# Own-token products turned by transposes, with the two halves added by VectorE

## What was changed

A join of the six products becomes two transposes of 128x128 blocks, into a half of bank 7 (two units fill the bank). After each second unit VectorE adds the two parts with one reduction, 128x256 from 128x512, straight into the tile that `finish` reads or overwrites. TensorE waits with the first transpose of each pair until VectorE has taken the pair before it out of the bank; ScalarE's `finish` waits for VectorE's reduction of the fourth unit instead of TensorE's join. In each engine's stream the new work stands where the join stands in STEPS: `b-1 join-q-1 own-q-2 scan-0 join-q-2 f-2 own-q-3 b-2 join-q-3 own-zH-0 scan-1 join-zH-0 f-3` is a stretch of that list. ScalarE's copy of `ps[7]` to `silu_in` or `qr` goes away.

```diff
--- before.py
+++ after.py
@@ -132,6 +132,8 @@
 GATES = ("f", "b")
 PACKED = [n for n, (m, u) in enumerate(UNITS) if m not in GATES]
 SCAN = D // UC
+FOLDED = ("hq", "q", "zH", "zA", "gA", "gH")
+FOLD = units_of(*FOLDED)
 PLAIN = [n for n, (m, u) in enumerate(UNITS) if m in ("i", "v") or (m, u) in OUT_WHOLE]
 SPLIT = [n for n, (m, u) in enumerate(UNITS) if m in ("f", "b", "k") or ((m, u) in OWN and m != "mod")]
 FIRST_TAIL = SPLIT.index(UNITS.index(TAIL[0]))
@@ -310,7 +312,7 @@
         hi_ready, lo_ready = sem("hi_ready"), sem("lo_ready")
         plain_used, gacc_ready = sem("plain_used"), sem("gacc_ready")
         prod_ready, prod_copied = sem("prod_ready"), sem("prod_copied")
-        joined, own_free = sem("joined"), sem("own_free")
+        joined, own_free, folded = sem("joined"), sem("own_free"), sem("folded")
         dve_chain, act_chain, pool_chain = sem("dve_chain"), sem("act_chain"), sem("pool_chain")
         sig_c, sc_ready, mod_final = sem("sig_c"), sem("sc_ready"), sem("mod_final")
         ssx_ready, rrx_ready = sem("ssx_ready"), sem("rrx_ready")
@@ -389,6 +391,11 @@
 
             eng.wait_ge(joined, OWN.index((what, 3)) + 1)
 
+        def fold_half(what, u):
+
+            at = 2 * P * (FOLD.index((what, u)) % 2)
+            return ps[7][:, at:at + 2 * P]
+
         def half_columns(i):
             return slice(i * HO // 2, (i + 1) * HO // 2)
 
@@ -513,8 +520,17 @@
                                   c["sel"], start=True, stop=True)
                     last.then_inc(joined, 1)
                     return
-                elif u == 0 and what != "wo":
+                elif what == "wbh" and u == 0:
                     pe.wait_ge(own_free, FINISHED.index(what))
+                elif what in FOLDED and u % 2 == 0:
+                    pe.wait_ge(folded, FOLD.index((what, u)) // 2)
+                if what in FOLDED:
+                    half = fold_half(what, u)
+                    for cb in range(2):
+                        last = nc.tensor.transpose(half[:, cb * P:(cb + 1) * P], prod[:, o % 2, cb * P:(cb + 1) * P],
+                                                   ident)
+                    last.then_inc(joined, 1)
+                    return
 
                 dst = ps[2 if what == "wo" else 7]
                 for cb in range(2):
@@ -990,19 +1006,13 @@
 
             def finish(what):
 
-                own_wait(act, what)
+                act.wait_ge(folded, FOLD.index((what, 3)) // 2 + 1)
                 if what == "q":
-                    f(qr[:], ps[7], ACT.Copy)
-                    f(qsq[:], ps[7], ACT.Square).then_inc(own_free, 1)
+                    f(qsq[:], qr[:], ACT.Square).then_inc(own_free, 1)
                 elif what in ("gA", "gH"):
-                    f(zg[what][:], ps[7], ACT.Sigmoid).then_inc(own_free, 1)
+                    f(zg[what][:], zg[what][:], ACT.Sigmoid).then_inc(own_free, 1)
                 else:
-                    if what != "hq":
-
-                        act.wait_ge(silu_ready, ("hq", "zH", "zA").index(what))
-                    f(silu_in[:], ps[7], ACT.Copy)
-                    link(f((hq if what == "hq" else zg[what])[:], ps[7], ACT.Sigmoid))
-                    act.sem_inc(zsig_ready, 1)
+                    f((hq if what == "hq" else zg[what])[:], silu_in[:], ACT.Sigmoid).then_inc(zsig_ready, 1)
                     act.sem_inc(own_free, 1)
 
             def halves(ap, l, which):
@@ -1367,6 +1377,14 @@
             def maps(ap):
                 return ap.rearrange("p (g d) -> p g d", d=DH)
 
+            def fold(what, u):
+
+                dve.wait_ge(joined, OWN.index((what, u)) + 1)
+                dst = qr if what == "q" else silu_in if what in ("hq", "zH", "zA") else zg[what]
+                parts = ps[7].rearrange("p (cb a t) -> p cb t a", a=2, t=TOK)
+                v.tensor_reduce(dst[:, half_columns(u // 2)].rearrange("p (cb t) -> p cb t", t=TOK), parts, AX.X,
+                                ALU.add).then_inc(folded, 1)
+
             def finish(what):
 
                 dve.wait_ge(zsig_ready, ("hq", "zH", "zA").index(what) + 1)
@@ -1426,10 +1444,11 @@
                         decays_b(*at)
                 elif what == "own":
                     next_lo(*at)
-                elif what == "join" and at[1] == 3:
-                    if at[0] in ("hq", "zH", "zA"):
+                elif what == "join" and at[1] % 2 == 1:
+                    fold(*at)
+                    if at[1] == 3 and at[0] in ("hq", "zH", "zA"):
                         finish(at[0])
-                    if at[0] == "hq":
+                    if at == ["hq", 3]:
                         decays_b(0)
                 elif what == "k":
                     key_squares(*at)
```

## The computation

```python
q_l = _apply_rope(_qk_heads(h @ _cols(W, "attn_q"), q_norm_gain[l]), cos, sin) * q_scale
o_a = _diff_attention(q_l, jnp.concatenate([k_c, k_l], axis=3), ...)
q_h = jax.nn.silu(h @ _cols(W, "hgrn_q"))
f_l = _log_forget(h @ _cols(W, "hgrn_f_fwd"), lb_f)
b_l = _log_forget(h @ _cols(W, "hgrn_f_bwd"), lb_b)
o_h, o_hc = _hgrn2_bidir(q_h, f_l, b_l, v_hl, ...)
ya = (_rms(o_attn, subln_g) * (1.0 - lam_init)) * jax.nn.silu(h @ _cols(W, "attn_z"))
yh = _rms(o_hgrn, hgrn_g) * jax.nn.silu(h @ _cols(W, "hgrn_z"))
g_a, g_h = jnp.split(jax.nn.sigmoid(h @ _cols(W, "merge_gate")), 2, axis=-1)
x = x + gate * ((g_a * (ya @ w_ba) + g_h * (yh @ w_bh)) @ w_o)
```

## Baseline

| | before |
|---|---|
| time, median of 3 runs | 506.08 us (505.7 to 506.74) |
| span of the profiled core (core 5) | 501.5 us |
| spans of the eight cores | 491.8 to 501.5 us |
| TensorE matmul busy | 478.0 us (95%) |
| VectorE busy | 298.7 us (60%) |
| ScalarE busy | 227.1 us (45%) |
| GpSimd busy | 70.2 us (14%) |
| share of TensorE in the chain that ended last | 87% |
| window 100 to 130 us: TensorE, VectorE, ScalarE busy | 30.00, 21.81, 13.87 us |
| window 220 to 250 us: the same | 30.00, 17.62, 10.79 us |

### Profiler output for the unedited kernel

How to read it: one execution, slowest core, us unless ns; L and a number is a source line. 1 busy time by engine, 2 the same in 40 slices (tenths; PEclk the granted TensorE clock), 3 DMA queues, 4 the chain that set the end, 5 groups by cost and what they waited for, 6 DMA issues and landing times.

```text
span 501.5 us, 8688 instructions; the slowest of 8 cores (491.8 to 501.5 us)
## 1 busy us (share of the span) xinstructions
PE 478.0 (95%) x3170; PEld 415.8 (83%) x3170; DVE 298.7 (60%) x474; ACT 227.1 (45%) x337; POOL 70.2 (14%) x80
## 2 busy tenths in 40 slices
PE   0999799899999999999999999999999999999997
PEld 0454489799898898989999999997777998889997
DVE  1245785985867798787385757565675200357581
ACT  3544736544532654444264544266555300447340
POOL 0100200000000000000569672333000000000000
PEclk9999999999999999999999999999999759999999
DMA  8989467554454334545304040400044089338800
GB/s 241 332 280 253 155 209 235 186 169 145 157 172 158 127 126 144 193 169 207 130 3 169 0 169 2 169 1 1 6 164 167 1 250 341 112 157 275 312 2 22
DMA packets 12745, 76.60 MB, mean 153 GB/s; under 512 B 1376, under 2 KB 1952, under 8 KB 5024
## 3 DMA queue, kind: packets, MB, share of 16 engines
q1 hardware_dynamic: 12704, 76.05, 44.9%
HBM read 75.79 MB, written 0.26 MB: 152 GB/s over the span
## 4 chain that ended last, share of the span: by engine, by line
PE 87%; ACT 3%; DVE 3%; DMA 3%; issue 3%; POOL 0%; SPq 0%; ACTq 0%; DVEq 0%; POOLq 0%
PE PS L455 16%; PE PS L456 15%; PE PS L457 15%; PE PS L483 4%; PE PS L470 4%; PE PS L471 4%; PE PS L536 4%; PE PS L550 3%; PE PS L522 2%; PE PS L605 2%; PE PS L724 2%; DMA wraw<-w_units 2%; PE PS L604 2%; PE PS L796 2%; PE PS L797 2%
## 5 line engine op out<-in xcount | busy, mean ns | idle before, releaser
L1226 DVE TENSOR_TENSOR wsplit<-wraw,wsplit 128x2048 fp32r<-128x2048 f32 (+1 forms) x44 | 85.0, 1942 | 34.5 <-ACT wsplit L893 33.3
L893 ACT ACTIVATE wsplit<-wraw 128x2048 fp32r<-128x2048 f32 (+1 forms) x44 | 70.5, 1605 | 9.2 <-DMA wraw<-w_units 8.3
L455 PE MATMUL PS<-hT,wsplit 128*128 128x512 f32 (+1 forms) x192 | 69.8, 364 | 1.4 <-DVE hT L1267 1.3
L456 PE MATMUL PS<-hT,wsplit 128*128 128x512 f32 (+1 forms) x192 | 68.1, 354 | 0.0
L457 PE MATMUL PS<-hT,wsplit 128*128 128x512 f32 (+1 forms) x192 | 68.1, 354 | 0.0
L455 PE MATMUL PS<-wsplit,hT 128*128 128x256 f32 x192 | 55.3, 288 | 0.0
L457 PE MATMUL PS<-wsplit,hT 128*128 128x256 f32 x192 | 54.3, 283 | 0.0
L456 PE MATMUL PS<-wsplit,hT 128*128 128x256 f32 x192 | 54.3, 283 | 0.0
L470 PE MATMUL PS<-wsplit,hown 128*128 128x256 f32 x192 | 47.2, 285 | 1.8 <-POOL hown L1620 1.6
L471 PE MATMUL PS<-wsplit,hown 128*128 128x256 f32 x192 | 46.2, 280 | 0.0
L455 PEld LDWEIGHTS PS<-hT,wsplit 128*128 128x128 f32 x192 | 36.3, 189 | 7.9 <-issue 3.2
(11 more groups left out here) (252 smaller groups left out, 990.2 us busy)
## 6 DMA issues: line engine op xcount, KB each, us to landing
wraw<-w_units SPq DMA_DIRECT2D x47, 1024.0 KB, 6.5
wraw<-w_f SPq DMA_DIRECT2D x8, 512.0 KB, 3.9
wraw<-w_b SPq DMA_DIRECT2D x8, 512.0 KB, 3.6
xt<-tokens SPq DMA_DIRECT2D x3, 1024.0 KB, 11.9
wraw_more<-w_units SPq DMA_DIRECT2D x3, 1024.0 KB, 10.0
wraw_scan<-w_units SPq DMA_DIRECT2D x3, 1024.0 KB, 6.9
wraw_exp<-w_units SPq DMA_DIRECT2D x3, 1024.0 KB, 8.4
wraw_key<-w_units SPq DMA_DIRECT2D x2, 1024.0 KB, 12.3
```

The costliest lines, as they stand in the source:

```text
L455: mm(dst, xh, yh, start=first, stop=False)
L456: mm(dst, xh, yl, start=False, stop=False)
L893: f(split_buffer(m)[:, 0, :, 0:w], raw_unit(n), ACT.Copy).then_inc(hi_ready, 1)
L1226: v.tensor_tensor(s[:, 1, :, 0:w], raw_unit(n), s[:, 0, :, 0:w].bitcast(F32), ALU.subtract).then_inc(lo_ready, 1)
```

## On the chip

Change in run time: +13.1%.

The kernel after the change takes 571.3 us, the median of the runs on the same chip as 505.9 us for the kernel before. The ratio is 1.131 (95% interval 1.127 to 1.134): slower by 65 us.

What follows compares the result with a forecast made beforehand. TensorE was taken to set the pace, busy 30.00 of 30 us from 100 to 130 us. 4 x 6.1 + 3 x 7.2 + 3.5 = 49.5 us, less 3.7 saved, net 45.8: 550 us, range 541 to 556.

Steps and rivals of the forecast that it cites:

- The direction and the main cause: Whole kernel: slower, chance 0.96, because TensorE and ScalarE wait for VectorE's reductions standing behind a head's decays.
- four of 6.1 us: Joins of q, zH, zA, gA: TensorE waits some 6.1 us each for a reduction behind VectorE's decays.
- three of 7.2 us: After the fourth units of q, zH, zA: ScalarE's finish waits for the reduction, delaying its copy to prod, 7.2 us each.
- one delay of 3.5 us: First unit of q: the reduction begins only at about 93.4 us, so ScalarE's copy comes some 3.5 us later.
- the last term of the sum: Net cost of 45.8 us: a little less if a stalled TensorE eases other waits or its clock, giving 550 us.
- The saving of the transposes: TensorE's joins: 0.22 us saved each, at most 5.4 us for 24; 3.7 us counted for 17 outside the stalls.
- eight stalls: Four waits at q, zH, zA, gA, three after fourth units of q, zH, zA, one at q's first unit: 49.5 us.
- The named way to the other side: VectorE, idle 8 of 30 us, takes the reductions in time; the saving stands, about 501 us; chance of faster 0.03.

## Review

### Why the prediction was wrong

**The direction and the main cause were right.** Predicted was that the new waits of TensorE, and of ScalarE, for a reduction that VectorE does only behind a head's decays would cost far more than the transposes save. These waits, with a lower clock of TensorE behind each, are the cause of the 65 us: with the reduction issued ahead of the split and the decays, and nothing else changed, the kernel took 500.3 us and not 571.3. VectorE and ScalarE take their instructions in the order written, so ScalarE's copy to `prod` stood 8.01 us behind a finish that waited for the reduction. The Trainium skill says the same of them in "TensorE: Matmul & The Clock Gate", section "Architectural detail: the array is 16× 32×32, not 1× 128×128" ("ACT/DVE are strict FIFO"), and the trace agrees.

**The waits were sized slightly too short.** Predicted were four of 6.1 us, three of 7.2 us and one delay of 3.5 us, 49.5 us. Measured were waits of 6.4 to 6.8 us, 7.5 us, and 5.8 us at the first unit of q, together 54.4 us; about 2 us of the last had been there before. So the cost added was some 52 us, 3 us over the term of the sum. Two of the terms don't follow from the durations named with them. The 7.2 us were counted from the end of VectorE's decays at 132.65 us, with 0.65 us of reduction, 0.6 of ScalarE's finish and 0.4 of its copy. They give 134.3, which is 7.1 us behind the 127.21 us at which TensorE started the join before. The 3.5 us belong to a reduction that starts at 93.4 us. With the same durations the copy then ends at 95.05, 2.6 us later than the 92.5 us of before. Measured there were 3.8 us of waiting more than before, with a table load of ScalarE of 1.28 us between the reduction and its finish.

**The step that failed is the last term of the sum, "a little less if a stalled TensorE eases other waits or its clock".** That put the sign of the clock the wrong way round. Before, TensorE was busy 30.00 of 30 us with a clock of 1.00. After, it stood idle 5.8 to 7.5 us eight times, and behind each of these waits it worked at 0.50 of the full clock for 2.6 to 5.8 us, 35 us in all, half of which is an estimate of the time lost; the mean over 64 to 300 us was 0.85. The multiplications of 512 columns started 0.43 us apart there, later 0.23. The Trainium skill has a rule for this in "TensorE: Matmul & The Clock Gate", section "What's actually happening": the clock follows how busy TensorE has been of late, with 1.2 GHz when idle and 2.4 GHz when busy. In this stage the trace agrees, with 0.50 behind the eight waits and 1.00 between them. Two runs show that the idle time is the cause here. With the kernel before made to wait at seven joins, without any transpose or reduction, 39.7 us of waits cost 60.2 us. With the kernel after given 418 useless multiplications inside its waits, the clock of that stage was 1.00 and the time fell from 571.3 to 554.3 us. So the clock was worth 17 us here and 20 us in the other run. With the missing term the prediction's 550 us become 567; the 3 us of longer waits bring them to 570, against 571.3 measured. (The terms of the sum give 506.1 + 45.8 = 551.9 us; the 550 had some 2 us taken off for the easing that didn't come.)

**The saving of the transposes was about right.** Predicted were at most 5.4 us (24 joins at half of 0.45 us), of which 3.7 us were counted, for 17 joins. The prediction names eight stalls, so 16 joins are left, 3.6 us. With the waits gone the kernel was 4.5 us faster than the one before (ratio 0.991, 0.988 to 0.994), and TensorE's busy time was 473.6 against 478.0 us. No wait of TensorE for one of VectorE's 12 reductions of 0.68 us was left there. The 4.5 us are what the whole change gives without its waits; no run has the transposes alone.

**The named way to the other side, 501 us if VectorE takes the reductions in time, isn't what this change does, but is what it could do.** With the reductions issued ahead of the split and the decays the kernel took 500.3 us. VectorE's 8 idle us of 30 were enough in sum; what mattered was the place of the reduction in the order.

The account: waits, some 52 us; half clock behind them, 17 us; transposes, 4.5 us saved. That gives 64.5 us, and 65.4 were measured. It is less exact for the kernel with its waits filled by useless work: 52 less 4.5 is 47.5 us, and 49.5 were measured over the kernel before. These 2 us stay open.

### What to carry to other kernels

When work moves to an engine that is "idle a quarter of the time", look at which instructions stand ahead of it in that engine's stream when its input is ready, and who waits for it: here the place of nine reductions of 0.68 us decided over 71 us. Put a short instruction that releases the bottleneck engine ahead of long ones that release nobody soon. When a change makes a fully busy TensorE wait, price the wait with the half clock behind it: here 54 us of waits brought 17 us on top.

### What the runs showed of the hardware

Useless work on TensorE made this kernel faster: 418 multiplications in the waits, 51.3 us of recorded busy time, took 17.0 us off, with the clock at 1.00 and not 0.85 in the stage.

A low clock can also stand where TensorE didn't wait. Two cores of the kernel before, from 380 to 430 us (core 2, then core 5):

```profile
380.00:430.00 50.00, 50.00 (x300) 43.58 (x299) 11.51 (x17) 16.18 (x24) 0.00 (x0) 1.00 0.62 218
380.00:430.00 50.00, 50.00 (x252) 43.84 (x250) 8.14 (x18) 13.93 (x22) 0.00 (x0) 0.83 0.59 195
```

On core 5 the clock is 0.50 from 396 to 412.8 us, though TensorE is recorded as busy all the time; ahead of it stand 16 multiplications with one moving column and the first of 32 with 64. Core 2 runs the same program at 1.00. Three of the eight cores before have this stretch, with spans of 500.4 to 501.5 us against 491.8 to 497.1 us for the others, and all eight after the change. The slowest core has it in both kernels, so it isn't part of the 65 us; its cause stays open.

A join by multiplication of 128x64 float32 operands stands in the trace as four records for two instructions of the program, and the join by two transposes of 128x128 as two (x48 for 24 joins). Where neither waits, the next product starts 0.36 us after the start of such a join by multiplication (143.24 to 143.60 us in the kernel before) and 0.13 us after that of one by transposes (145.48 to 145.61 us in the kernel with the reductions issued early). Whether the transposes themselves count as busy time for the clock can't be told from these runs, since there are only two in a row between long multiplications.
